# A router on raw residual sums, a first expert refill in halves, and first loads in halves, in a hybrid decoder layer

**Profile.** How to read it: one execution, slowest core, us unless ns; L and a number is a source line. 1 busy time by engine, 2 the same in 40 slices (tenths; PEclk the granted TensorE clock), 3 DMA queues, 4 the chain that set the end, 5 groups by cost and what they waited for, 6 DMA issues and landing times.

```text
span 700.1 us, 8323 instructions
## 1 busy us (share of the span) xinstructions
PE 630.0 (90%) x3520; PEld 425.5 (61%) x3520; DVE 229.2 (33%) x514; ACT 143.8 (21%) x361; POOL 13.1 (2%) x18
## 2 busy tenths in 40 slices
PE   4999999999999999999999999998587489858996
PEld 2588868855687878888888854644142233314344
DVE  2005436443396552555420113632020110202223
ACT  3015213223231115111200001221010102101144
POOL 1000000000001110100000000000000000000000
PEclk9999999999999999999999999999798889979999
DMA  9913354343311306306309683989999999999901
GB/s 351 400 50 122 121 188 173 121 183 121 120 61 61 121 0 241 121 0 241 121 14 398 295 359 152 415 347 423 431 427 423 430 421 431 426 426 425 392 2 61
DMA packets 15158, 168.22 MB, mean 240 GB/s; under 512 B 1680, under 2 KB 2192, under 8 KB 3216
## 3 DMA queue, kind: packets, MB, share of 16 engines
q1 hardware_dynamic: 15120, 167.67, 58.7%
HBM read 166.62 MB, written 1.05 MB: 239 GB/s over the span
## 4 chain that ended last, share of the span: by engine, by line
PE 77%; DMA 18%; DVE 2%; ACT 1%; issue 0%; SPq 0%; ACTq 0%
PE ps L570 75%; DMA s_segments<-w_expert 6%; DMA s_wslot<-w_expert 6%; DMA s_work<-w_expert 5%; DMA s_wslot<-w_gz 2%; PE ps L656 1%; DVE s_xn L1513 0%; ACT s_work L1249 0%; PE ps L591 0%; SPq L505 0%; ACT L1478 0%; DVE s_x L1986 0%; ACT s_work L1404 0%; DVE s_work L1572 0%; DVE s_work L1577 0%
## 5 line engine op out<-in xcount | busy, mean ns | idle before, releaser
L570 PE MATMUL ps<-s_aux,s_wslot 128*128 128x256 f32 (+1 forms) x1040 | 225.2, 380 | 0.6 <-ACT s_mid L1243 0.6
L570 PEld LDWEIGHTS ps<-s_aux,s_wslot 128*128 128x128 f32 (+1 forms) x1040 | 190.8, 188 | 29.6 <-issue 3.4
L570 PE MATMUL ps<-s_wslot,s_work 128*32 128x512 f32 (+1 forms) x304 | 61.4, 612 | 20.1 <-DMA s_work<-w_expert 10.9
L570 PE MATMUL ps<-s_work 128*32 128x512 f32 (+9 forms) x280 | 73.6, 445 | 1.4 <-DVE s_work L1711 0.8
L570 PE MATMUL ps<-s_segments,s_work 128*32 128x512 f32 (+3 forms) x156 | 61.5, 531 | 7.9 <-DVE s_x L1986 7.9
L570 PE MATMUL ps<-s_wslot,s_aux 128*128 128x512 f32 (+1 forms) x192 | 55.9, 448 | 0.7 <-DMA s_wslot<-w_gz 0.7
L570 PE MATMUL ps<-s_mid,s_work 128*32 128x512 f32 x80 | 41.4, 678 | 13.6 <-DMA s_wslot<-w_expert 13.6
L570 PEld LDWEIGHTS ps<-s_wslot,s_aux 128*128 128x128 f32 x192 | 29.9, 196 | 23.1 <-issue 21.9
L1980 DVE TENSOR_TENSOR s_kv_win<-s_kv_win,ps 128x256 f32<-128x256 f32 x8 | 3.4, 421 | 123.9 <-ACT s_kv_win L1430 123.9
L570 PE MATMUL ps<-s_mid,s_wslot 128*128 128x256 f32 x192 | 43.3, 380 | 0.0
L570 PEld LDWEIGHTS ps<-s_wslot,s_work 128*32 128x32 f32 x304 | 15.9, 120 | 44.1 <-issue 20.0
(11 more groups left out here) (327 smaller groups left out, 657.8 us busy)
## 6 DMA issues: line engine op xcount, KB each, us to landing
s_wslot<-w_expert SPq DMA_DIRECT2D x15, 2048.0 KB, 17.5
s_wslot<-w_g SPq DMA_DIRECT2D x8, 2048.0 KB, 8.6
s_wslot<-w_expert SPq DMA_DIRECT2D x15, 1024.0 KB, 19.0
s_work<-w_expert SPq DMA_DIRECT2D x6, 2048.0 KB, 20.2
s_segments<-w_expert SPq DMA_DIRECT2D x5, 2048.0 KB, 22.3
s_mid<-w_expert SPq DMA_DIRECT2D x5, 2048.0 KB, 18.2
s_wslot<-w_b SPq DMA_DIRECT2D x4, 2048.0 KB, 8.4
s_work<-w_expert SPq DMA_DIRECT2D x6, 1024.0 KB, 21.9
```

Source lines behind the costliest of these rows:

```text
L570: return pe.matmul(out, lhsT, rhs, start=start, stop=stop, skip_group_check=True)
```

**Starting point.**

| | before |
|---|---|
| time, median of 3 (range) | 702.31 us (701.4 to 702.7) |
| profiled execution, its own time | 701.88 us |
| profiled execution, span | 700.1 us |
| PE busy | 630.0 us, 90% |
| DVE busy | 229.2 us, 33% |
| ACT busy | 143.8 us, 21% |
| POOL busy | 13.1 us, 2% |
| DMA | 168.22 MB, mean 240 GB/s |
| chain that ended last | PE 77%, DMA 18%, DVE 2%, ACT 1% |

**Task.**

```python
# x: (256, 1024); h = RMSNorm(x) * g_mix
proj = h @ w_in                      # all segments of the four branches
u = sum(sigmoid(gate_n) * (y_n @ w_branch[n]) for n in range(4))
x = x + u @ w_out

def hier_moe(h, w_grp, w_exp, w_gate, w_up, w_down):      # h = RMSNorm(x) * g_ffn
    grp_p = softmax(h @ w_grp)                            # 4 groups
    g_w, g_i = top_k(grp_p, 1)
    exp_logits = (h @ w_exp).reshape(T, 4, 8)
    in_grp = take_along_axis(exp_logits, g_i)             # 8 experts of that group
    e_l, e_i = top_k(in_grp, 2)
    e_w = softmax(e_l) * g_w
    # 32 experts: out += e_w * (silu(h @ w_gate[e]) * (h @ w_up[e])) @ w_down[e]

x = x + hier_moe(...)
x = x + (p @ w_ple_proj) * sigmoid(RMSNorm(x) @ w_ple_gate)
out = RMSNorm(x)
```

**Modification.** Start: the DMA of `w_gz` is split in two halves with x's second tile between them; the projection of tile 0 goes chunk by chunk behind the halves, with the transposes of tile 1 inside it; four matmuls on zeros run before. Router: x itself is transposed, g_ffn is multiplied in when PSUM is copied to x2T, and the inverse RMS enters in the exponentials. The top two are found in every group, then masked with the chosen group. The normalized rows for the gather come from VectorE for tile 0 and from GpSimd for tile 1. Loads: the slots are renamed so that expert 3 goes before the output projection; gate/up weights are stored chunk-major (chunk, gate or up, column), and experts 7 to 10 load them in halves, the first when the first quad's gate/up pass is at its middle.

```diff
-        e_slot = [work, first_free[1], first_free[0], first_free[2], arena, mid, aux]
+        e_slot = [work, first_free[1], first_free[0], aux, first_free[2], mid, arena]
+        HALVES = (7, 8, 9, 10)
...
             sp.dma_start(cst[:, 0:C_FIRST], a["cst"][:, 0:C_FIRST]).then_inc(ld_first, 16)
+            sp.dma_start(ring[0][:, 0:4 * 536], a["w_gz"][:, 0:4 * 536]).then_inc(ld_gz0, 16)
             sp.dma_start(xv[:, 1, :], x_dram[:, 1, :]).then_inc(ld_x[1], 16)
-            load(0)
+            sp.dma_start(ring[0][:, 4 * 536:8 * 536], a["w_gz"][:, 4 * 536:8 * 536]).then_inc(ld_w[0], 16)
...
-            sp.wait_ge(wo_done, 3)
+            sp.wait_ge(u_done, 16)
             load_gate_up(3)
             load_down(3)
+            sp.wait_ge(wo_done, 3)
+            load_gate_up(4)
+            load_down(4)
             sp.wait_ge(wo_done, 4)
-            for e in (4, 5):
-                load_gate_up(e)
+            load_gate_up(5)
+            load_down(5)
+            load_gate_up(6)
+            sp.wait_ge(xc_done, 4)
+            load_down(6)
+            for half in range(2):
+                sp.wait_ge(gu_done if half else gu_half, 1)
+                for e in HALVES:
+                    c = slice(2048 * half, 2048 * (half + 1))
+                    sp.dma_start(home(e)[:, c], w_exp[e, :, c]).then_inc(ld_gu[e // 4 % 2], 16)
+            for e in HALVES:
                 load_down(e)
-            sp.wait_ge(rt_done, 1)
-            load_gate_up(6)
-            load_down(6)
...
+            pe.wait_ge(zeros_ready, 1)
+            for _ in range(4):
+                mm(ps[:, 7, :], hT[:, 0:P], hT[:, P:P + 512], True, True)
             pe.wait_ge(ld_first, 16)
-            norm_T(0, 0)
-            norm_T(0, 1)
+            norm_T(0)
...
+                            if g == 0 and c % 4 == 0:
+                                pe.wait_ge(hT_done, 1 + c // 4)
+                                if c:
+                                    arrived(pe, it)
+                                else:
+                                    pe.wait_ge(ld_gz0, 16)
+                            if g == 0 and c == 6:
+                                norm_T(1)
...
-                        norm_T(1, 0)
+                        x2_T(0, 0)
+                        x2_T(0, 1)
...
+                        if q == 1 and dh == 1 and c == 5:
+                            x2_T(1, 0)
...
+            def router(q, half):
+
+                pe.wait_ge(hT_done, 3 + 2 * q + half + 1)
+                for c in range(4 * half, 4 * half + 4):
+                    last = mm(ps[:, 4, 64 * q:64 * q + 36], x2T[:, c, q * P:(q + 1) * P], wrv[:, c, :], c == 0, c == KD - 1)
+                return last
+
+            router(0, 0)
+            router(0, 1)
+            x2_T(1, 1)
+            router(1, 0)
+            router(1, 1).then_inc(rt_done, 1)
+
+
+            pe.wait_ge(xc_done, 2)
+            keep_clock(4)
...
-                w = [home(4 * k + i)[:, 0:4096].rearrange("p (b c n) -> p b c n", b=2, c=KD) for i in range(4)]
+                w = [home(4 * k + i)[:, 0:4096].rearrange("p (c b n) -> p c b n", b=2, c=KD) for i in range(4)]
...
+                    if k == 0 and c == KD // 2 - 1:
+                        last.then_inc(gu_half, 1)
...
+            step.on(dve.tensor_reduce(gm, L4, X, ALU.max))
+            dep(dve.tensor_reduce(m1g, E4, X, ALU.max))
...
+            tt(by_group(mask), c4, each(goh), ALU.mult).then_inc(m_mask, 1)
...
+            pool.wait_ge(ld_moe, 16 * 3)
+            pool.wait_ge(x2_done, 4)
+            for half in range(2):
+                c = slice(4 * half, 4 * half + 4)
+                pstep.on(pool.tensor_tensor(xnv[:, 1, half * 512:(half + 1) * 512].rearrange("p (c i) -> p c i", c=4),
+                                            by_c(xv[:, 1, :])[:, c, :], by_c(gffn)[:, c, :], ALU.mult))
+            pool.wait_ge(pool_step, pstep.n)
+            pool.wait_ge(inv_done, 2)
+            for half in range(2):
+                c = xnv[:, 1, half * 512:(half + 1) * 512]
+                pool.tensor_tensor(c, c, rstd[:, 1:2].to_broadcast([P, 512]), ALU.mult).then_inc(xc_done, 1)
```

More of the change, by code:

```diff
@@ L50 @@
 SLOT = KD * 776
[L53 to L56, removed]
+C_ID, C_VEC, C_SMALL = 0, 128, 226
+C_FIRST = 258
+C_TRI64, C_BLK64, C_TRI32 = 258, 386, 514
+C_CM32, C_CM64, C_SCAN, C_CBIAS = 642, 646, 648, 904
 C_CVALID = C_CBIAS + HEADS * QT * N_CMP
@@ L165, in wk @@
             wo[0] += n
-            assert wo[0] <= 8064, wo[0]
+            assert wo[0] <= 8192, wo[0]
             return v
@@ L268, in hybrid_layer @@
         assert C_FIRST + 888 <= C_IOTA
-        gffn = yT_a[:, :]
+        gffn = arena[:, 4096:5120]
         ys = [arena[:, SLOT_E:SLOT_E + 512], gth[1][:, :]]
         sil, act_tok, actT = kv_win[:, 0:256], kv_win[:, 256:512], kv_win[:, 512:768]
-        wr = work[:, SLOT_E:SLOT_E + KD * 36]
-        strict, ones = (work[:, SLOT_E + 288 + k * P:SLOT_E + 288 + (k + 1) * P] for k in range(2))
+        wr = kv_win[:, 0:KD * 36]
+        strict, ones = (kv_win[:, 288 + k * P:288 + (k + 1) * P] for k in range(2))
+        x2T = work[:, SLOT_E:SLOT_E + KD * T].rearrange("p (c t) -> p c t", c=KD)
         gath = work[:, SLOT_E:SLOT_E + 1024].rearrange("p (c s) -> p c s", c=KD)
@@ L315, in hybrid_layer @@
         wo_done, x2_done = sem("wo_done"), sem("x2_done")
-        sum_done, xc_done, hT_act = sem("sum_done"), sem("xc_done"), sem("hT_act")
-        rt_done, rt_sub, rt_exp, rt_d, rt_e = sem("rt_done"), sem("rt_sub"), sem("rt_exp"), sem("rt_d"), sem("rt_e")
+        sum_done, xc_done = sem("sum_done"), sem("xc_done")
+        rt_done, rt_sub, rt_exp = sem("rt_done"), sem("rt_sub"), sem("rt_exp")
+        inv_done, gu_half = sem("inv_done"), sem("gu_half")
         gu_done, silu_done, act_done, down_done, sc_done, acc_done = (
@@ L439, in hybrid_layer @@
         pick = ys[0][:, 0:MAX_OVER * EXPERTS].rearrange("p (k e) -> p k e", k=MAX_OVER)
-        gexp, gm, m1, m2, mn = rt[:, 72:80], rt[:, 80:82], rt[:, 82:84], rt[:, 84:86], rt[:, 86:88]
+        gexp, gm, mn = rt[:, 72:80], rt[:, 80:82], rt[:, 86:88]
         gw, e21, w1, w2 = rt[:, 88:90], rt[:, 90:92], rt[:, 92:94], rt[:, 94:96]
         goh = rt[:, 96:104].rearrange("p (q n) -> p q n", q=2)
-        gpen = rt[:, 104:112].rearrange("p (q n) -> p q n", q=2)
+        m1g, m2g, mng, gcand = (rt[:, at:at + 8].rearrange("p (q n) -> p q n", q=2) for at in (104, 112, 120, 0))
         iom = rt[:, 128:160]
@@ L467, in hybrid_layer, with by_c @@
         PLE_TILES = [(0, 0, 0, 512, 2), (0, 1, 0, 512, 3), (1, 0, 0, 512, 0), (1, 1, 0, 256, 1), (1, 1, 256, 256, 6)]
+        def by_c(v):
+            return v.rearrange("p (i c) -> p c i", c=KD)
         block = ctx.enter_context(nc.Block())
@@ L523, in _ @@
             load_down(2)
-            sp.wait_ge(wo_done, 3)
+            sp.wait_ge(u_done, 16)
             load_gate_up(3)
             load_down(3)
+            sp.wait_ge(wo_done, 3)
+            load_gate_up(4)
+            load_down(4)
             sp.wait_ge(wo_done, 4)
-            for e in (4, 5):
-                load_gate_up(e)
+            load_gate_up(5)
[9 more added lines that the diff above has]
+            for e in HALVES:
                 load_down(e)
-            sp.wait_ge(rt_done, 1)
-            load_gate_up(6)
-            load_down(6)
-            for group in ((7, 8, 9, 10), (11, 12, 13), (14, 15, 16, 17), (18, 19, 20, 21), (22, 23, 24, 25), (26, 27)):
+            for group in ((11, 12, 13), (14, 15, 16, 17), (18, 19, 20, 21), (22, 23, 24, 25), (26, 27)):
                 for e in group:
@@ L570, in mm, with norm_T, x2_T @@
                 return pe.matmul(out, lhsT, rhs, start=start, stop=stop, skip_group_check=True)
-            def norm_T(m, q):
-                if m != 1:
-                    pe.wait_ge(xn_done, q + 1 if m == 0 else 2 + q + 1)
+            def norm_T(q):
                 for half in range(2):
-                    if m == 1:
-                        pe.wait_ge(xc_done, 2 * q + half + 1)
+                    pe.wait_ge(xn_done, 2 * q + half + 1)
                     for i in range(4):
                         c = 4 * half + i
-                        src = xnv[:, q, c * P:(c + 1) * P]
-                        last = pe.transpose(ps[:, 2 * q + half, i * P:(i + 1) * P], src, ident)
+                        last = pe.transpose(ps[:, 2 * q + half, i * P:(i + 1) * P], xnv[:, q, c * P:(c + 1) * P], ident)
                     last.then_inc(xT_done, 1)
+            def x2_T(q, half):
+                pe.wait_ge(x2_done, 2 * q + half + 1)
+                for i in range(4):
+                    c = 4 * half + i
+                    last = pe.transpose(ps[:, 2 * q + half, i * P:(i + 1) * P], xv[:, q, c * P:(c + 1) * P], ident)
+                last.then_inc(xT_done, 1)
             def x3_T(q):
@@ L1004, in gather @@
                 for half in range(2):
-                    if not first:
+                    if first:
```

(114 more changed lines are left out.)

35 lines of the change are left out of this document (9 added, 26 removed).

**Forecast.** TensorE was taken as the limit up to the output projection's end, the DMA weight stream in the expert stretch. Start 6 + router 4 + refill 3.5 = 13.5 us, 702.3 to 688.8; predicted 689.0 us, range 685.5 to 694.0.

**After the run.** Run time went down by 1.6%.

| | before | after |
|---|---|---|
| time, median (range) | 702.38 us (701.4 to 702.7, 4 runs) | 691.16 us (689.93 to 692.69, 4 runs) |
| ratio after / before, 95% interval | | 0.9844 (0.9832 to 0.9857) |
| profiled execution, its own time | 701.88 us | 691.37 us |
| profiled execution, span | 700.1 us | 689.5 us |

A forecast was written before the change was run, and what follows sets the result against it.

The forecast's parts named there:

- The start: First projection of tile 0: its group ends near 16.2 us instead of 22.4, 6 us on TensorE's path.
- the router term: Router after the output projection: transposing raw sums removes normalizing before the last transposes; logits about 4 us earlier than 444.78.
- the early load of expert 3: Slot 3 filled before the output projection uses idle DMA time there, so seven slots are full; no size given.
- The limits: TensorE until the output projection ends, then the weight stream; starting that stream earlier moves the end by as much.
- The selection: Choice of experts in the router: it keeps 18 small VectorE operations, so nothing more comes from it.
- GpSimd's time: Rows before the gather: GpSimd's four passes over 512 columns have some 7 us before the gather wants them.
- the rival in which they take over 6 us each: GpSimd's strided products make gather and first refill 20 us later, kernel 708 us; chance of slower 0.02.
- The refill in halves: First refill waits for the middle of the gate/up pass, 3.5 us before its end.
- The stream: Expert weight loads after the refill starts: unchanged in bytes.

**Why the prediction was right in its total, and where its steps were not.**

**The main cause.** The change gains 11.2 us (702.4 to 691.2 us) because two kinds of waiting shrink. Up to the output projection TensorE sets the pace, and it begins its work earlier and warm. From there on the stream of expert weights sets the pace, 98 MB whatever the kernel does, and the DMA engines are idle for less of it: 239.1 us for the stretch instead of 245.2, at 411 GB/s instead of 400. Most of that is in the 21 us of the first three pieces of the output projection, where idle DMA time fell from 9.9 to 2.3 us because expert 3 is loaded into a slot that is free by then; with experts 3 and 4 loaded later, the busy DMA share there fell back from 0.89 to 0.56. Built up in steps, by medians, the gain is: the new router alone 2.2 us (702.1 to 699.9 us), the earlier load of expert 3 with the first refill in halves 5.4 us more (to 694.5 us), the new start 3.3 us more (to 691.2 us). That is 10.9 us; the kernel before took 702.1 us beside these runs and 702.4 us beside the changed kernel.

**The total was forecast at 13.5 us and came to 11.2; part of that is luck.** The start was put 2.7 us too high, two errors inside the router term cancelled, and the early load of expert 3, without which the terms do not add up, was given no term.

**The limits were named rightly, their rule too widely.** The prediction said that whatever starts the refill stream (the loads that reuse a slot) earlier moves the end by as much. With the early load of expert 3 in place this held: with the first refill undivided, 3.4 us later, the kernel took 3.3 us more. Without it, it failed: with the new router alone the refill was issued 3.8 us earlier and the kernel gained 2.2 us.

**The start was sized at 6 us and is worth 3.3 us.** This step failed. The prediction took the last four chunks of the first projection at 1.8 us, and a chunk is two instructions of 0.43 us: its own row had 16 instructions for eight chunks in 7.13 us, which makes 3.6 us for four. They took 3.8 us. Its own terms (12.9 + 1.8 + 1 us) also add up to 15.7 us and not to the 16.2 that it gives. The first half of the first group's weights landed at 9.8 us where about 8 was forecast; the first four chunks kept TensorE busy until 13.45 us, so that the second half, there at 13.6 us instead of 12.9, cost only 0.2 us of waiting. The group ended at 18.1 us where 16.2 us was forecast. The warm matmuls are most of what was gained: without them the kernel took 693.5 us, 2.4 us more. The prediction used the warm rate throughout without giving them a term. The halves and the new order of loads are worth about 1 us, by medians whose ranges overlap.

**The router was sized at 4 us; the refill did come 3.8 us earlier for it, but two steps inside were wrong and cancelled.** Against the begin of the output projection the logits came 2.9 us earlier, not 4: from the last addition to x to the logits it is 4.0 us instead of 7.4, but this addition comes 0.4 us later, behind the four transposes that were put inside the last piece of the projection. The selection (the top two of each group and the choice of the group) was said to bring nothing. It took 5.0 us instead of 4.5, since VectorE waited for GpSimd; with GpSimd idle the new one took 3.7 us. And the first matmuls on the mask, the selection's result, had stood 1.2 us behind it in the kernel before (450.50 against 449.31 us), held up by ten instructions issued to keep TensorE busy. These took 6.1 us, the first of them 0.85 us apart, with a granted clock of 0.52 from 444.5 to 447.9 us; ten at 0.43 us would have ended ahead of the mask (an estimate). Now there are eight, they took 3.7 us at a granted clock of 1.00, and the wait was gone. It was also gone, to within 0.1 us, in the run with the undivided refill, where the eight took 5.4 us with a granted clock of 0.53 in the first 3.4 us: eight do not hold the mask up even so. Nor is the term a sum of its own: alone the router gave 2.2 us, because the DMA engines had only 2.7 us of idle time before the first refill.

**GpSimd's time was judged rightly, its side effect was not seen.** Its four products make the second tile's rows for the gather. They took 6.7 us of the some 7 us that the prediction allowed, and were through at 441.2 us, ahead of the gather at 444.4 us. So the rival in which they take over 6 us each and hold up the gather by 20 us did not come: they took 2.3 us and 1.1 us each. But VectorE operations ran beside them at 0.77, 0.62 and 0.43 us, and with GpSimd idle at 0.17, 0.17 and 0.23 us. Moving the rows back to VectorE was still worse, 693.3 us.

**The refill in halves was sized at 3.5 us and gave 3.3 us, but only together with the early slot.** The early slot is the one that expert 3 is loaded into before the output projection. The prediction gave this load no term and said that the seven slots would be full by then. That condition carries 5.2 us: with experts 3 and 4 loaded later the kernel took 696.3 us although its refill was issued as early. The terms are not independent prices: undoing the start, the halves and the early slot one at a time costs 3.3 + 3.3 + 5.2 us, 11.8 us, and together 8.7 us.

**The stream was said to be unchanged in bytes, and was.** But it ran at 425 instead of 427 GB/s over 190 us, which is 0.9 us of the 7.2 us by which the refill was earlier. The halves, the early slot and the new start are not the cause, as the run without all three also shows 425 GB/s; what is left (the order of the weights in memory, the router, or only the execution) stays open.

**What to carry to other kernels.**

Where a stream of loads sets the pace, count its idle time from the first byte to the last, and ask of every change whether it fills a hole: an earlier release is worth at most the hole that would stand there without it, and here a slot filled in an idle stretch was what let an earlier refill count. Before a term is priced by instructions, count how many instructions the row has for one step of the loop. Two traces of the same start may differ by a microsecond in when the first weights land, so small gains there are sized by repeated times and not by one pair of traces.

**What the runs showed of the hardware.**

**VectorE waits for GpSimd on some operations only.** In the changed kernel GpSimd's products ended at 439.05, 440.17 and 441.23 us (each begin plus duration: 436.71 + 2.34, 439.13 + 1.04, 440.13 + 1.10). The long VectorE operations ended at 439.08, 440.19 and 441.30 us, each within 0.1 us of one of these, and each reads two operands from SBUF. Reductions and operations with one operand in PSUM took their usual 0.21 us in the same stretch, while GpSimd was busy (439.32 and 438.06 us). One operation with a single operand did wait: a TENSOR_SCALAR from SBUF to SBUF, begun at 436.45, took 0.34 us and ended at 436.79 us, within 0.1 us of the first product's end (434.44 + 2.32 = 436.76), and 0.17 us with GpSimd idle. The Trainium skill, "SBUF — State Buffer", section "Who interferes with whom", says that a VectorE instruction with two SBUF inputs contends with a GpSimd instruction that reads SBUF, that the one that comes second blocks while the other holds the shared ports, that a VectorE instruction with at most one SBUF input doesn't contend outside the modes that use two ports, and that tensor_scalar can enter such a mode. This trace agrees, the TENSOR_SCALAR included, though no row shows in which mode it ran. Two operations with two SBUF inputs took 0.21 us (439.00 and 440.12 us): they began as one product ended and the next began.

**TensorE at half its rate.** In the kernel before, about the first six instructions of the first group came 0.85 us apart and the rest 0.43 us apart, after 0.67 us of waiting and only transposes before; behind four matmuls on zeros the same instructions came 0.43 us apart from the first, after 1.33 us of waiting. The granted clock reads 1.00 in both stretches, so here the spacing shows what the column doesn't. Further on it does show: with the rows on VectorE, after 2.37 us of idle TensorE it was 0.69 over the next 5.3 us, and after idle times of 1.54 and 0.40 us around ten small matmuls it stayed at 1.00 in the changed kernel. The work before a stretch did not settle it alone: the same router instructions, with the same gaps, were followed by 1.00 in the changed kernel and by 0.53 in the run with the undivided refill. A factor of two is that of the levels 1.2 and 2.4 GHz, which the Trainium skill, "TensorE: Matmul & The Clock Gate", section "What's actually happening", gives for the cold and the busy engine; the spacings agree.

**A shortened wait can cost its own gain.** Behind the 2.37 us of idle time above the gather took 1.5 us longer (5.39 instead of 3.84 us, granted clock 0.69 instead of 1.00), in matmuls that had nothing to do with the wait.
